# Convolution taps of the dense stages moved from VectorE to GpSimd, between its gathers

## The diff under test

In the three dense stages the convolution is taken out of VectorE's stream and put into GpSimd's, ahead of the gathers 25 to 51 of each stage of gathers. There are 62 operations per stage, two or three ahead of each of these 27 gathers: the first tap with the bias for each channel tile, and then for each of the 30 other taps a product and an addition, each over both channel tiles (256 elements per partition). Each operation waits for the one before it. The opening dense part keeps its convolution on VectorE.

```diff
+TAPS_AT = 25
+TAPS_IN = 27
...
+            def taps(ci, first, end):
+                term = htok[:, ci % 2, D - CT * P:].rearrange("p (i s) -> p i s", i=CT)
+                weights = prm_of("conv_w").rearrange("p (i t) -> p i t", i=CT)
+                for n in range(first, end):
+                    tap, i = divmod(n, CT)
+                    if n == 0:
+                        eng.wait_ge(padded, ci + 1)
+                    else:
+                        eng.wait_ge(conv_step, ci * (CT * TAPS - 1) + n)
+                    if tap == 0:
+                        ins = nc.gpsimd.tensor_scalar(cacc[:, i, :], pad[:, i, 0:P], gain("conv_w", i * TAPS),
+                                                      gain("conv_b", i), ALU.mult, ALU.add)
+                    elif i == 0:
+                        ins = nc.gpsimd.tensor_tensor(term, pad[:, :, tap:tap + P],
+                                                      weights[:, :, tap].unsqueeze(2).to_broadcast([P, CT, P]), ALU.mult)
+                    else:
+                        ins = nc.gpsimd.tensor_tensor(cacc[:, :, :], cacc[:, :, :], term, ALU.add)
+                    ins.then_inc(conv_step if n < CT * TAPS - 1 else conv_ready, 1)
+
             for n in range(NG):
                 q, k = divmod(n, TOP)
 
+                ph, m = divmod(n, PER)
+                if ph < NST - 1 and TAPS_AT <= m < TAPS_AT + TAPS_IN:
+                    taps(ph + 1, *(CT * TAPS * (m - TAPS_AT + i) // TAPS_IN for i in range(2)))
                 if k == 0:
                     eng.wait_ge(idx_ready, q + 2 if q else 1)
...
-                if ci:
-                    yield from taps_by_six(ci)
...
-            def taps_by_six(ci):
-
-                at = BEGIN[ci]
-                terms = htok[:, ci % 2, :].rearrange("p (t s) -> p t s", t=SIX + 2)
-                weights = prm_of("conv_w")
-                before = CT * TAPS - 1 + (ci - 1) * (CONV_OPS - 1)
-                n = 0
-                for i in range(CT):
-                    yield at + conv_tick(n)
...
-                    v.tensor_scalar(terms[:, 0, :], pad[:, i, 0:P], gain("conv_w", i * TAPS), gain("conv_b", i),
-                                    ALU.mult, ALU.add).then_inc(conv_step, 1)
-                    n += 1
-                    for g in range(GROUPS):
...
-                        v.tensor_tensor(terms[:, 1:SIX + 1, :], windows(pad[:, i, tap:tap + P], SIX),
-                                        w.unsqueeze(2).to_broadcast([P, SIX, P]), ALU.mult).then_inc(conv_step, 1)
-                        yield at + conv_tick(n + 1)
-                        eng.wait_ge(conv_step, before + n + 1)
-                        v.tensor_reduce(total, terms[:, rows, :].rearrange("p t s -> p s t"), AXX, ALU.add).then_inc(conv_step, 1)
-                        n += 2
-                for tap in range(1 + SIX * GROUPS, TAPS):
-                    for i in range(CT):
...
-                        stt(cacc[:, i, :], pad[:, i, tap:tap + P], gain("conv_w", i * TAPS + tap), cacc[:, i, :],
-                            ALU.mult, ALU.add).then_inc(conv_step if n < CONV_OPS - 1 else conv_ready, 1)
-                        n += 1
```

More of the change, by code:

```diff
@@ L68 @@
 TP = P + 1
-SIX = 6
-GROUPS = 3
-CONV_OPS = CT * (1 + 2 * GROUPS + TAPS - 1 - SIX * GROUPS)
+TAPS_AT = 25
+TAPS_IN = 27
 PER = PH * TOP
@@ L151, in back @@
     return bass.AP(ap.tensor, ap.offset + step * (n - 1), [[pstep, pn], [-step, n]])
-def windows(ap, n):
-    pair, line = ap.ap
-    return bass.AP(ap.tensor, ap.offset, [pair, [1, n], line])
 def begun(pieces):
@@ L1834, in conv @@
                     tap, i = divmod(n, CT)
-                    yield at + 14 + n * (29 if ci else 25) // (CT * TAPS)
+                    yield at + 14 + n * 25 // (CT * TAPS)
                     if n == 0:
-                        eng.wait_ge(padded, ci + 1)
+                        eng.wait_ge(padded, 1)
                     elif n >= CT:
@@ L1858, in conv @@
                 done(ins, name)
-            def taps_by_six(ci):
-                at = BEGIN[ci]
-                terms = htok[:, ci % 2, :].rearrange("p (t s) -> p t s", t=SIX + 2)
-                weights = prm_of("conv_w")
-                before = CT * TAPS - 1 + (ci - 1) * (CONV_OPS - 1)
-                n = 0
-                for i in range(CT):
-                    yield at + conv_tick(n)
[L1869 to L1872, removed]
-                    v.tensor_scalar(terms[:, 0, :], pad[:, i, 0:P], gain("conv_w", i * TAPS), gain("conv_b", i),
-                                    ALU.mult, ALU.add).then_inc(conv_step, 1)
-                    n += 1
-                    for g in range(GROUPS):
[L1877 to L1881, removed]
-                        v.tensor_tensor(terms[:, 1:SIX + 1, :], windows(pad[:, i, tap:tap + P], SIX),
-                                        w.unsqueeze(2).to_broadcast([P, SIX, P]), ALU.mult).then_inc(conv_step, 1)
-                        yield at + conv_tick(n + 1)
-                        eng.wait_ge(conv_step, before + n + 1)
-                        v.tensor_reduce(total, terms[:, rows, :].rearrange("p t s -> p s t"), AXX, ALU.add).then_inc(conv_step, 1)
-                        n += 2
-                for tap in range(1 + SIX * GROUPS, TAPS):
-                    for i in range(CT):
-                        yield at + conv_tick(n)
-                        eng.wait_ge(conv_step, before + n - (0 if n == 2 * (1 + 2 * GROUPS) else 1))
-                        stt(cacc[:, i, :], pad[:, i, tap:tap + P], gain("conv_w", i * TAPS + tap), cacc[:, i, :],
-                            ALU.mult, ALU.add).then_inc(conv_step if n < CONV_OPS - 1 else conv_ready, 1)
-                        n += 1
             def attention(ci):
@@ L2173 @@
 BEST_OP = 8
-def conv_tick(n):
-    many = CT * (1 + 2 * GROUPS)
-    return 14 + n * 17 // (many - 1) if n < many else 32 + (n - many) * 11 // (CONV_OPS - many)
 def route_tick(q, n):
```

## The computation

```python
def conformer_conv(u, conv_w, conv_b, ln_g, ln_b):
    val, gate = jnp.split(u, 2, axis=-1)
    y = val * jax.nn.sigmoid(gate)
    y = lax.conv_general_dilated(
        y, conv_w[:, None, :].astype(y.dtype), window_strides=(1,),
        padding=[(CONV_WIDTH - 1, 0)], dimension_numbers=('NWC', 'WIO', 'NWC'),
        feature_group_count=D_CONV) + conv_b
    ...
    return jax.nn.silu(y32).astype(u.dtype)

def peer_ffn(h, w_q, sub_keys, u_tab, v_tab):
    ...
        u_e = jnp.take(u_tab, expert, axis=0)
        v_e = jnp.take(v_tab, expert, axis=0)
        act = jax.nn.gelu(jnp.einsum('chkd,cd->chk', u_e, xc).astype(jnp.float32))
        return jnp.einsum('chk,chkd->cd', (gate * act).astype(v_e.dtype), v_e)

def reference(...):
    for l in range(DEPTH):
        h = rmsnorm(x, norm_mix_g[l])
        proj = h @ w_in[l]
        p_conv, p_attn, p_ssm = jnp.split(proj, [2 * D_CONV, 2 * D_CONV + 3 * D_ATTN], axis=-1)
        y_conv = conformer_conv(p_conv, conv_w[l], conv_b[l], conv_ln_g[l], conv_ln_b[l])
        ...
        x = x + peer_ffn(rmsnorm(x, norm_ffn_g[l]), peer_wq[l], peer_sub_keys[l],
                         peer_u[l], peer_v[l])
```

## Where the time went without the edit

| what | value |
|---|---|
| time, median of 3 runs | 1692.99 us (1692.38 to 1693.43) |
| time of the profiled execution | 1692.75 us |
| its span in the trace | 1690.8 us |
| busy: TensorE, VectorE, ScalarE, GpSimd | 91%, 70%, 44%, 34% |
| moved by DMA | 675.12 MB, mean 399 GB/s |
| GpSimd gathers | 512, mean 1132 ns each |
| granted clock of TensorE | 0.991 |

### Its profile

How to read it: one execution, slowest core, us unless ns; L and a number is a source line. 1 busy time by engine, 2 the same in 40 slices (tenths; PEclk the granted TensorE clock), 3 DMA queues, 4 the chain that set the end, 5 groups by cost and what they waited for, 6 DMA issues and landing times.

```text
span 1690.8 us, 19069 instructions
## 1 busy us (share of the span) xinstructions
PE 1537.8 (91%) x6354; PEld 892.0 (53%) x6354; DVE 1176.2 (70%) x2825; ACT 743.0 (44%) x2021; POOL 581.6 (34%) x527
## 2 busy tenths in 40 slices
PE   9999999899999999888999889888999999777786
PEld 8757774347567656433645446434756554222332
DVE  7821899974877659987555668995556667666655
ACT  4142534663464333385433353375444434333333
POOL 0000443433334324343333343343334445343341
PEclk9999999999999999999999999999999999999999
DMA  9656999999999999999999999999999999999997
GB/s 386 257 201 222 392 418 422 406 412 420 420 420 422 421 421 421 420 418 421 420 422 421 420 421 421 393 420 407 422 412 409 421 421 421 421 422 421 421 421 295
DMA packets 94002, 675.12 MB, mean 399 GB/s; under 512 B 10424, under 2 KB 10704, under 8 KB 12496
## 3 DMA queue, kind: packets, MB, share of 16 engines
q0 software_dynamic: 73728, 536.90, 76.6%
q1 hardware_dynamic: 20032, 136.74, 20.0%
q10 hardware_dynamic: 144, 0.26, 0.0%
HBM read 672.81 MB, written 1.05 MB: 399 GB/s over the span
## 4 chain that ended last, share of the span: by engine, by line
PE 35%; DMA 29%; DVE 14%; ACT 6%; issue 2%; POOL 0%; ACTq 0%; POOLq 0%
DMA slots<-expert_rows,expert 28%; PE bank L1018 19%; PE bank L488 7%; DVE slots L2086 6%; PE bank L691 3%; PE bank L985 2%; PE bank L1001 2%; ACT diag L1534 1%; DVE sg L1583 1%; ACT L1551 1%; ACT coef L1556 1%; PE bank L778 1%; DMA ring<-w_blocks 1%; PE bank L756 1%; DVE htok L1907 1%
## 5 line engine op out<-in xcount | busy, mean ns | idle before, releaser
L1018 PE MATMUL bank<-slots,diag 128*128 128x512 f32 x1914 | 901.3, 606 | 130.1 <-ACT diag L1534 125.1
L1156 POOL DMA_INDIRECT slots<-expert_rows,expert x512 | 579.7, 1132 | 1085.2 <-PE bank L1018 877.2
L2086 DVE CUSTOM_DVE_ANT_0 slots<-slots,htok 128x1024 f32<-128x1024 f32 x512 | 625.5, 1222 | 372.3 <-DMA slots<-expert_rows,expert 371.4
L1018 PEld LDWEIGHTS bank<-slots,diag 128*128 128x128 f32 x1914 | 345.4, 192 | 547.9 <-issue 322.5
L1551 ACT ACTIVATE gel<-dot 128x2 f32<-128x2 f32 (+1 forms) x258 | 52.4, 203 | 620.7 <-DVE dot L2086 620.3
L488 PEld LDWEIGHTS bank<-hT,ring 128*128 128x128 f32 x1488 | 179.4, 192 | 41.6 <-issue 40.1
L488 PE MATMUL bank<-hT,ring 128*128 128x128 f32 x1488 | 180.7, 275 | 1.6 <-ACT hT L1192 1.0
L1534 ACT ACTIVATE diag<-ident,coef 128x128 f32<-128x128 f32 x479 | 168.4, 394 | 9.0 <-PE bank L1018 0.6
L1556 ACT ACTIVATE coef<-gel,gexp 128x1 f32<-128x1 f32 x512 | 123.2, 287 | 10.4
L1551 ACT ACT_TABLE_LOAD x67 | 86.0, 1283 | 1.2
L1583 DVE SCALAR_TENSOR_TENSOR x<-slots,coef,x 128x1024 f32<-128x1024 f32 (+1 forms) x34 | 43.1, 1266 | 15.0 <-ACT coef L1556 14.9
(11 more groups left out here) (366 smaller groups left out, 1521.8 us busy)
## 6 DMA issues: line engine op xcount, KB each, us to landing
ring<-w_blocks SPq DMA_DIRECT2D x89, 1024.0 KB, 9.4
slots<-w_blocks SPq DMA_DIRECT2D x24, 1024.0 KB, 11.1
slots<-expert_rows,expert POOLq DMA_INDIRECT x512, 15.6
kept<-w_blocks SPq DMA_DIRECT2D x4, 1024.0 KB, 12.0
keys<-w_blocks SPq DMA_DIRECT2D x2, 1024.0 KB, 10.5
kv<-w_blocks SPq DMA_DIRECT2D x2, 1024.0 KB, 14.2
prm<-small SPq DMA_DIRECT2D x2, 768.0 KB, 12.8
x<-x_rows SPq DMA_DIRECT2D x2, 512.0 KB, 11.2
```

The source lines that it names most:

```text
L1018: last = mm(bank[h][:, :], diag[:, i % DIAGS, :], slots[:, SLOT[n], D + h * 512:D + (h + 1) * 512], start=m == 0, stop=n == end - (ph == N ...
L1156: nc.gpsimd.indirect_dma_start(slots[:, s, :], None, (experts0_d, experts1_d)[n // PER // NC], bass.IndirectOffsetOnAxis(ap=idx[q % 2][:, ...
L2086: v.tensor_tensor_reduce(out=slots[:, s, 0:D], in0=slots[:, s, 0:D], in1=htok[:, ph % 2, :], scale=1.0, scalar=0.0, op0=ALU.mult, op1=ALU.add,
```

## On the chip

Slower: a run takes 2.3% more time than it did.

The changed kernel takes 1732.32 us (median of four executions, 1727.65 to 1733.97), against 1693.09 us, the median of four of the kernel before: a ratio of 1.0227, 95% interval 1.0215 to 1.0239, or 39 us slower.

A forecast was written before the change was run, and what follows sets the result against it. The prediction took the kernel as DMA-bound with VectorE close behind. Held-up VectorE, +11 us in each of two stages and less in the other, partly hidden by queued transfers, gave +10 us in all: 1703 us, range 1686 to 1724.

The forecast's parts named there:

- The transfers are the limit: In the taps: DMA moves 424 GB/s typically, 363 GB/s at worst, so the kernel is DMA-bound with VectorE close behind.
- the relief of VectorE: Per dense stage 24.7 us leave VectorE, which could only fill the DMA's holes: an upside of some 4 us.
- GpSimd's operations of 256 elements: 60 per dense stage, estimated at 0.58 us each, twice that if each input costs a pass.
- the sum of GpSimd's own time: Per dense stage, 35 to 70 us of operations plus 31 us of gathers fit into roughly 98 us.
- the hold-up: In the taps, each of 60 GpSimd operations holds VectorE for about 0.6 us, 36 us in all; gathers issue later.
- The charge to VectorE: 36 us come back for 24.7 removed: +11 us in each of two stages without VectorE slack, less in the other.
- TensorE also waits for the last tap: At the end of the taps TensorE waits for GpSimd's last one; no size of its own was given.
- Queued transfers hide part of it: Transfers already queued hide part of the delay in the dense stages, so only +10 us in all was allowed.

## Looking back

### Why the direction was right and the size wrong

The main cause: GpSimd, the engine that issues the gathers, got more work than fits between them. In the 27 gathers of a dense stage it makes 62 operations of about 1.0 us, 66 us with their gaps, where it had waited 51 to 56 us for slots before. With the issues it is busy for 96 to 97 us, where these gathers had taken 84 to 89 us. Hardly any of them waits for a slot now; GpSimd issues each one later than a slot is free, and the transfers fall from 420 to 347, 368 and 361 GB/s over the three stretches of about 105 us. That is 43 us of transfers more missed than before, against 39 us measured (1693.09 to 1732.32 us). Since the transfers run near their limit elsewhere, little of it comes back. The same kind and number of operations, reading two tiles, took 1734.38 us packed into 27 gathers and 1694.08 us spread over 54.

The operations take 1.0 us because VectorE reads beside them. Those that overlapped no VectorE instruction with two SBUF inputs took 0.61 to 0.63 us (products) and 0.72 to 0.74 us (additions); 62 of these and 27 issues of 1.13 us make 72 us and would fit.

Point by point:

- **The transfers are the limit and the relief of VectorE is worth little, some 4 us: right, and even less.** With the taps of the dense stages left out altogether the kernel took 1691.07 us, 2 us under the kernel before, though VectorE was busy for 60 us less. The relief itself was put at 24.7 us per stage, from the lengths of single instructions; as busy time of the engine it was 20 us. Successive instructions overlap in part: the 132 single taps of 0.342 us in the kernel before are busy for 39.0 us, not for 45.1.
- **GpSimd's operations of 256 elements were bounded at 0.58 to 1.17 us: the mean of 1.0 us lies inside.** At their shortest they took 0.61 and 0.72 us. The Trainium skill, page "GPSIMD Engine Reference", section "Elementwise — side-by-side cycle accounting", gives about 2.6 cycles per element for two inputs; at its 1.2 GHz 256 elements would be 0.55 us by an estimate from that page. The shortest product lies a tenth above that, the mean nearly twice as high.
- **The step that failed is the sum of GpSimd's own time.** The prediction found that 35 to 70 us of operations and 31 us of gathers fit into 98 us "if neither engine holds up the other". The span was too long: it was scaled up from two short windows, and the issue times show 84 to 89 us. The upper end, 101 us, did not fit even into the 98. And the hold-up, which it then forecast, it charged to VectorE alone: the stretching of GpSimd's own operations and the late gathers got no term. With 62 x 1.03 + 31 = 95 us against 84 to 89 us, GpSimd is over its time in each of three stages.
- **The charge to VectorE, +11 us in each of two stages, was the wrong place for the cost.** VectorE lost 63 us in three stages, 0.34 us for each operation and not 0.6, which is just what it had been relieved of: its busy time is 1178.8 us, after 1176.2 before. But with the same loss (1179.5 us) and the operations spread out the kernel took 1694.08 us. Lost VectorE time turns into less waiting for gathers to land, as gained time turns into more.
- **What the held reads do cost comes through GpSimd.** With operations that only write, 0.72 us per pair with its gaps, the kernel took 1691.47 us; at 0.98 us per pair it took 1712.39 us. VectorE was undisturbed in both (busy for 1115.8 and 1116.5 us, against 1115.7 with the taps left out). One sum holds for both lengths and for the real operations: GpSimd's time for them in the three stages, less the 50.6 + 56.2 + 54.8 = 162 us that it had waited for slots there. That is 134 - 162, nothing over, for the short writes; 182 - 162 = 20 us for the long ones, which cost 19; and 199 - 162 = 37 us for the real operations, which cost 39. That the real taps would be free at 0.67 us is inferred from the writes and from the 22 operations that ran undisturbed, since no run took the waits from the taps themselves.
- **"TensorE also waits for the last tap": true, 31.6 us in three waits, and without a price.** With the sum released before the first operation TensorE waited for GpSimd nowhere and the kernel took 1734.38 us, not less than the changed kernel's 1732.32 us.
- **"Queued transfers hide part of it": true for a small part.** In the taps of the three dense stages the gathers fell 19.2, 16.5 and 18.5 us behind those of the kernel before, and 2.0, 5.7 and 5.0 us of it were made good by the end of each stage. The prediction allowed +10 us in all; some 40 us were left.

The granted clock of TensorE fell to 0.57 in the 20 us stretch from 320 us, where TensorE was busy for 7 us only; for part of that stretch it had its lower level of 1.2 GHz. The transfers had fallen before it, to 307 GB/s in the 20 us from 280 us, at a clock of 1.00, and TensorE's busy time grew by 9.4 us in all (1537.8 to 1547.2), less than a quarter of the loss even if every one of them had counted.

### What to carry to other kernels

When the engine that issues the gathers gets arithmetic as well, add up its own time, operations at their length beside a busy VectorE plus the issues, and set it against the span of exactly those gathers in the trace. If it comes out above, nearly every microsecond over is lost in a transfer-bound kernel, 11 to 17 us in each of three stages here; the same work over twice as many gathers cost 1 us. An engine that waits 50 us for slots in a stretch has these 50 us to give, and no more.

### What the runs showed of the hardware

- GpSimd's reads and VectorE's second SBUF input hold each other up. VectorE's product of two SBUF tiles of 512 elements went from 0.689 to 0.986 us (mean of 32), its product of a PSUM bank and an SBUF tile went from 0.687 to 0.682, and its dot product stayed at 1.224 us while GpSimd only wrote. This agrees with the Trainium skill, page "SBUF — State Buffer", section "Who interferes with whom": a VectorE instruction with two SBUF inputs contends with a GpSimd instruction that reads SBUF, and not with one that only writes it.
- The price fell on both sides. GpSimd's product took 0.61 to 0.63 us beside no such VectorE instruction and up to 1.69 us otherwise; a dot product took 1.22 us alone and 1.45 us on the mean where it overlapped a GpSimd operation. VectorE gave back 63 us of busy time for 189 us of GpSimd operations.
- GpSimd's memset of 256 elements per partition took 0.315 us and of 410 elements 0.443 us, with next to no spread at 256 (0.311 to 0.337 us).
